# A fused two-block transformer: some low halves on GpSimd, and early loads in a new order

**Profiler page.** One profiled execution on the slowest core, in us unless ns is written; L12 is line 12 of the kernel. 1 busy time (PEld: TensorE's weight loads), 2 busy tenths in 40 slices (PEclk: granted clock), 3 DMA queues, 4 the chain that ended last, 5 costly groups with the idle time before them and its releaser, 6 DMA issues.

```text
span 1292.6 us, 13005 instructions
## 1 busy us (share of the span) xinstructions
PE 985.4 (76%) x5422; PEld 568.8 (44%) x5422; DVE 520.9 (40%) x994; ACT 291.7 (23%) x469; POOL 29.0 (2%) x38
## 2 busy tenths in 40 slices
PE   3898999989999997999977565565555555655585
PEld 3676576877778876878743111011110111111131
DVE  6746689956876986786731000000000000000001
ACT  3532142644344335633321000000000000000000
POOL 0010000000000001001100000000000000000000
PEclk9897799999999998999979777776887887787888
DMA  9956425274677792332599999999999999999996
GB/s 383 426 184 255 163 115 197 77 312 151 272 283 271 300 360 92 131 129 100 224 430 426 429 431 431 430 431 430 430 431 430 430 430 429 431 431 430 431 430 262
DMA packets 41338, 415.54 MB, mean 321 GB/s; under 512 B 4928, under 2 KB 4928, under 8 KB 8000
## 3 DMA queue, kind: packets, MB, share of 16 engines
q1 hardware_dynamic: 38720, 407.33, 76.1%
q10 hardware_dynamic: 2560, 7.39, 1.5%
HBM read 413.65 MB, written 1.05 MB: 321 GB/s over the span
## 4 chain that ended last, share of the span: by engine, by line
PE 46%; DMA 44%; DVE 6%; ACT 3%; issue 1%; POOL 0%; DVEq 0%; SPq 0%
DMA ring<-in_w_egu 28%; DMA ring<-in_w_ed 11%; PE PS L671 8%; PE PS L673 8%; PE PS L672 8%; PE PS L936 4%; PE PS L1315 4%; DMA arena<-in_w_ed 2%; PE PS L566 2%; PE PS L1377 2%; PE PS L809 1%; DMA ring<-in_w_in 1%; DVE ring L1448 1%; PE PS L1371 1%; DMA CT<-in_consts 1%
## 5 line engine op out<-in xcount | busy, mean ns | idle before, releaser
L1315 PE MATMUL PS<-ring,arena 128*32 128x512 f32 (+1 forms) x1152 | 170.3, 725 | 113.1 <-DMA ring<-in_w_egu 112.8
L671 PE MATMUL PS<-ringR,arenaR 128*128 128x512 f32 (+1 forms) x512 | 206.8, 404 | 9.7 <-DVE arenaR L1632 4.1
L673 PE MATMUL PS<-ringR,arenaR 128*128 128x512 f32 (+1 forms) x512 | 203.2, 397 | 0.0
L672 PE MATMUL PS<-ringR,arenaR 128*128 128x512 f32 (+1 forms) x512 | 202.4, 395 | 0.0
L1408 DVE SCALAR_TENSOR_TENSOR arena<-arena,PS 128x256 f32<-128x256 f32 (+2 forms) x68 | 32.9, 497 | 366.7 <-ACT arena L2951 364.9
L1539 DVE TENSOR_TENSOR ringR<-ring,ringR 128x2048 fp32r<-128x2048 f32 (+1 forms) x66 | 148.4, 2253 | 55.4 <-ACT ringR L2490 55.3
L1315 PEld LDWEIGHTS PS<-ring,arena 128*32 128x32 f32 x1152 | 36.2, 128 | 236.2 <-DMA ring<-in_w_egu 176.3
L2490 ACT ACTIVATE ringR<-ring 128x2048 fp32r<-128x2048 f32 (+1 forms) x66 | 123.0, 1886 | 71.8 <-PE PS L673 37.4
L1377 PE MATMUL PS<-ring,arena 128*32 128x512 f32 x512 | 88.6, 828 | 53.9 <-DMA ring<-in_w_ed 53.3
L2951 ACT ACTIVATE arena<-PS 128x512 f32<-128x512 f32 (+1 forms) x12 | 6.7, 561 | 504.1 <-PE PS L1315 504.1
L671 PEld LDWEIGHTS PS<-ringR,arenaR 128*128 128x128 f32 x512 | 96.9, 189 | 33.8 <-DVE arenaR L1632 4.5
(11 more groups left out here) (356 smaller groups left out, 854.6 us busy)
## 6 DMA issues: line engine op xcount, KB each, us to landing
ring<-in_w_egu SPq DMA_DIRECT2D x48, 2048.0 KB, 35.5
ring<-in_w_ed SPq DMA_DIRECT2D x32, 2048.0 KB, 34.8
ring<-in_w_vad SPq DMA_DIRECT2D x40, 1024.0 KB, 7.6
ring<-in_w_egu SPq DMA_DIRECT2D x24, 1536.0 KB, 29.7
arena<-in_w_egu SPq DMA_DIRECT2D x16, 2048.0 KB, 35.7
ring<-in_w_in SPq DMA_DIRECT2D x22, 1024.0 KB, 7.7
ring<-in_w_gu SPq DMA_DIRECT2D x22, 1024.0 KB, 6.4
arena<-in_w_ed SPq DMA_DIRECT2D x11, 2048.0 KB, 32.5
```

The source lines that it names most:

```text
L671: mm(o, xh(k, t), hi[:, c], start=k == 0, stop=False)
L672: mm(o, xh(k, t), s.viewr[:, c], start=False, stop=False)
L673: i = mm(o, xl(k, t), hi[:, c], start=False, stop=k == nk - 1)
L1315: i = mm(PS[32 * ee:32 * ee + 32, b + a_, 0:fw], XEv[:, k, grp, 32 * ee:32 * ee + 32], wv[:, ee, a_, :], start=k == 0, stop=k == 7, tile_p ...
```

**Starting point.**

| what | before |
|---|---|
| median of 3 runs | 1294.34 us (1294.3 to 1294.4) |
| the profiled execution | 1294.55 us |
| its span | 1292.6 us |
| busy: PE, PEld, DVE | 985.4, 568.8, 520.9 us |
| busy: ACT, POOL | 291.7, 29.0 us |
| mean of DMA | 321 GB/s |
| the chain that ended last, by engine | PE 46%, DMA 44%, DVE 6%, ACT 3% |

**Task.**

```python
def first_block(x, c, ...):
    mod = silu(c) @ w_ada + b_ada                      # six rows: shift, scale, gate, twice
    h = rms_norm(x, g_pre_mix) * (1 + sc_m) + sh_m
    y = hybrid_mixer(h, w_in, ...) @ w_out             # "in1", attention, "out1"
    x = x + ga_m * rms_norm(y, g_post_mix)
    h = rms_norm(x, g_pre_ffn) * (1 + sc_f) + sh_f
    return x + ga_f * rms_norm(swiglu(h, w_gate_up, w_down), g_post_ffn)   # "gu", "dn"

def second_block(x, c, ctx, c_ctx, ...):
    mod, mod_c = silu(c) @ w_ada_2 + b_ada_2, silu(c_ctx) @ w_ada_2 + b_ada_2
    states = context_states(rms_norm(ctx, norm1) * (1 + mod_c[1]) + mod_c[0], w_in_2, ...)
    h = rms_norm(x, norm1) * (1 + mod[1]) + mod[0]
    x = x + mod[2] * token_mixer(h, w_in_2, w_out_2, states, ...)   # "in2", GLA and retention, "out2"
    h2 = rms_norm(x, norm2) * (1 + mod[4]) + mod[3]
    x = x + mod[5] * expert_choice_ffn(h2, ...)        # 16 experts
    return rms_norm(x, final_norm)
```

**Patch.** GpSimd, instead of VectorE, subtracts the high half from the weight for in1's slots 1 and 3, and TensorE waits for GpSimd's semaphore there. The parameters, the context input and the row "c2r" are loaded through SyncE's queue, after the weight loads in1 5, in1 7 and ada 27, instead of through ScalarE's. The silu of that row (a tanh on ScalarE, one pass on VectorE) moves from the start to the end of the attention lanes. The ring places 7 and 6 are given to the context later (at x1 and x3 instead of at a28). ScalarE's copies of the gated outputs for out2 also wait for the last slot of in2.

```diff
+CTX_FROM = {5: "a28", 7: "x1", 6: "x3"}
+LOWS_POOL = (1, 3)
...
-        first_ctx = len(ORDER)
+        first_ctx = {x: len(ORDER) + ATT_LOADS.index(k) for x, k in CTX_FROM.items()}
...
-            if n == first_ctx:
-                before_ctx = [holder[x] for x in CTX_PLACES]
-                for x in CTX_PLACES:
+            for x, f in first_ctx.items():
+                if n == f:
+                    before_ctx[x] = holder[x]
                     holder[x] = ("context", None)
...
-                free = range(KEPT) if n >= first_in2 else [x for x in range(NROT) if x not in CTX_PLACES or not first_ctx <= n < last_ctx]
+                free = range(KEPT) if n >= first_in2 else [x for x in range(NROT) if x not in CTX_PLACES or not first_ctx[x] <= n < last_ctx]
...
-                    w.wait_ge(*at(f"v {S} lo", n))
+                    w.wait_ge(*at("g in1 lo" if S == "in1" and n in LOWS_POOL else f"v {S} lo", n))
...
             low("in1", 0)
-            low("in1", 1)
             for _ in vads([2]):
                 pass
             low("in1", 2)
             for _ in vads([6, 3]):
                 pass
-            low("in1", 3)
             low("in1", 4)
...
             low("in1", 7)
-            silu_row(1)
...
             for k in ATT_DVE:
                 next(lanes[k])
+            silu_row(1)
             gate_col(0)
...
-            load("par", PT[:, 64:NPAR], D["params"][:, 64:NPAR])
-            load("ctx", CXv, D["ctx"].rearrange("(t p) d -> p t d", p=128))
-            load("c2r", CB[:, 1024:2048], row("c2r"))
             top_half("in1", 4)
...
-            w.wait_ge(*loaded("c2r"))
-            act(CBT[1], CB[:, 1024:2048], ACT.Tanh, scale=0.5).then_inc(*sig("a cb th", 1))
             load("rlog", rl_, row("rlog"))
...
             for k in ATT_ACT:
                 next(lanes[k])
+            w.wait_ge(*loaded("c2r"))
+            act(CBT[1], CB[:, 1024:2048], ACT.Tanh, scale=0.5).then_inc(*sig("a cb th", 1))
...
                     w.wait_ge(*at("pe gla ot", j))
+                    w.wait_ge(*at("pe in2 slot", len(PLAN["in2"]) - 1))
                     act(rnd(HH5)[:, 512 * j:512 * j + 512], PS[:, j, :], ACT.Copy).then_inc(*sig("a out2 xh", j))
...
                     w.wait_ge(*at("pe ret ot", j - 2))
+                    w.wait_ge(*at("pe in2 slot", len(PLAN["in2"]) - 1))
                     act(rnd(HH6)[:, 512 * j - 1024:512 * j - 512], PS[:, b, :], ACT.Copy).then_inc(*sig("a out2 xh", j))
...
             rstd("nx", dst=st1[:, 2:4], ms=st1[:, 0:2])
+            for n in LOWS_POOL:
+                s = slot("in1", n)
+                w.wait_ge(*s.ready)
+                w.wait_ge(*at("a in1 hi", n))
+                e.tensor_tensor(s.viewr, s.view, high("in1", n), ALU.subtract).then_inc(*sig("g in1 lo", n))
...
+                if k == ("in1", 5):
+                    e.dma_start(PT[:, 64:NPAR], D["params"][:, 64:NPAR]).then_inc(once["par"], 16)
+                if k == ("in1", 7):
+                    e.dma_start(CXv, D["ctx"].rearrange("(t p) d -> p t d", p=128)).then_inc(once["ctx"], 16)
+                if k == ("ada", 27):
+                    e.dma_start(CB[:, 1024:2048], row("c2r")).then_inc(once["c2r"], 16)
```

More of the change, by code:

```diff
@@ L484, in build @@
         turn = {k: n for n, k in enumerate(ORDER)}
+        before_ctx = {}
         PLACE, BEFORE, uses, holder = {}, {}, [0] * (NRAW + NHIGH + NMORE), [None] * (NRAW + NHIGH + NMORE)
@@ L542, in ctx_place @@
         def ctx_place(n):
-            return used(*before_ctx[n])
+            return used(*before_ctx[CTX_PLACES[n]])
         def out_ready(S, g, t):
```

**Effect.** Change in run time: +0.45%.

| | before | after |
|---|---|---|
| median (20 runs each) | 1293.53 us (1291.31 to 1298.37) | 1299.40 us (1291.63 to 1303.32) |
| ratio | 1 | 1.0045, 95% interval 1.0035 to 1.0054 |
| the profiled execution | 1294.55 us | 1295.94 us |

The kernel became 5.9 us slower, 0.45%, and its runs spread wider. The profiled execution of after is the second fastest of its 20, 3.5 us under their median. So its trace shows where time is lost and won, and the sizes come from the medians.

What follows compares the result with a forecast made beforehand. It took the chain to TensorE's fifth slot to bound the start, and expert loads keeping DMA at 430 GB/s to bound the end. Start 0, loads -0.4, silu +0.6, turn +3.8 gave +4.0 us: 1298.3, range 1292.5 to 1303.0.

Steps and rivals of the forecast that it cites:

- the main term: At the turn to the second w_out: two added waits delay the retention transposes and expert loads 3.8 us, whole to the end.
- Two terms ahead of it: Before the turn: the start, counted as 0, and loads with silu, -0.4 + 0.6 us.
- the turn: The passage from the second w_in (in2) to the second w_out (out2), where the two added waits act; +3.8 us.
- the second slot's low half: VectorE's low half for out2, at 620.05 before, was to end at 627.4; TensorE's second out2 slot would start then.
- The start: The first w_in slots, up to TensorE's fifth slot at 52.04: 1.1 us gained against delays at slots two and four, counted 0.
- an earlier weight load: At the start: without the three loads beside it, TensorE's fifth slot can land about 1.1 us earlier.
- its rival with a chance of 0.45: Slow side: GpSimd and VectorE take turns whenever both read two operands, costing 2 to 4 us more, 1301; chance 0.45.
- Its price of 4.5 us for such a pass: At the start: the skill's time for GpSimd's low-half pass; by it the passes would end about when TensorE asks.
- the earlier ring places: Earlier weight loads bring 0.4 us, since the ada products wait on each other and not on loads.
- the moved silu: The silu of the row, moved from the start to the end of the attention lanes, costs about 0.6 us.

**Why the prediction came out right.**

The prediction was 1298.3 us, 4 us slower, with a range of 1292.5 to 1303.0; measured were 1299.4 us, 5.9 us slower. The direction and the main term held. Two terms ahead of it were sized wrong, in opposite directions, and that the sum came so near is in part the luck that they cancel in part.

**The main cause is the wait at the turn, 3.8 us; GpSimd's reading passes are the second, and in the changed kernel they weigh as much.** The prediction said that ScalarE's copies for out2, which had run before in2's last slot ended, would wait for it, and that everything behind them in the programs of ScalarE and VectorE would move back, so that the expert loads would start 3.8 us later and the end with them. With only these two waits added to the kernel before, the time rose by 0.29% (0.19 to 0.39%), 3.8 us; without them the changed kernel fell from 1299.4 to 1294.6 us (5.3 us by the ratios). In the traces the first expert load is issued 16.0 us after the last in2 slot instead of 12.3. It reached the end whole, as said: DMA runs at 430 GB/s from soon after those loads to the end, and in the traces of all eight kernels the end came 661.6 to 662.5 us after the first of them.

Two steps of that account were inexact. By its own terms (618.8 us, some 5 us of VectorE's work, a pass of 2.28) the second slot's low half would have ended at about 626.1 and not at 627.4; with only the waits added VectorE needed 6.0 us for that work, and the low half ended at 627.9. And TensorE did not stand and wait for it. The pause of 2.16 us ahead of out2 was followed by a slow clock. The stretch of out2's first slot in the changed kernel:

```profile
616.00:618.50 2.50, 0.38 (x2) 0.00 (x0) 1.39 (x3) 1.85 (x4) 0.00 (x0) 1.00 0.46 98
618.50:625.50 7.00, 6.96 (x23) 5.57 (x24) 6.86 (x11) 4.11 (x5) 2.17 (x1) 0.76 0.28 117
625.50:631.20 5.70, 5.70 (x26) 4.58 (x25) 5.55 (x13) 1.92 (x1) 1.99 (x2) 1.00 0.00 0
```

The granted clock (third column from the end) was 0.76 there, so the first slot took 7 us where the next took 5.7, and ended just as VectorE finished the second slot's low half, at 625.43. At full clock TensorE would have had to wait those 1.3 us instead.

**The start was not 0.** It was counted as 0: 1.1 us won by an earlier weight load against delays by GpSimd. The win is there to the tenth: with the new loads and VectorE's low halves the fifth slot starts at 50.9 us instead of 52.0. But GpSimd's passes put it off by 3 us, to 53.95, and with VectorE's low halves back the changed kernel fell to 1293.7 us (5.2 us by the ratios). The mechanism was the one that the prediction carried as its rival with a chance of 0.45, at 2 to 4 us and 1301: GpSimd and VectorE take turns when both read two operands. VectorE's pass of 2.28 us took 6.66 us and ended 2.15 us after GpSimd's. When GpSimd was kept as long by passes that only write, VectorE's pass took 2.28 us again, and the time fell to 1293.4 us with the waits still in. The Trainium skill states this ("SBUF — State Buffer", "Who interferes with whom"): the two engines share a pair of ports under an exclusive lock, and a VectorE instruction with two SBUF inputs contends with a GpSimd instruction that reads SBUF, not with one that only writes. These traces agree that the passes exclude each other when both read, and that passes that only write do no harm; the ports themselves no trace shows. Its price of 4.5 us for such a pass ("GPSIMD Engine Reference", 3.1) is near the 4.75 us measured for the pass that did not wait.

**The other loads were perhaps worth more than was counted.** The prediction gave 1.1 us to the earlier weight, 0.4 to the earlier ring places and took 0.6 off for the moved silu, 0.9 us in all. Measured alone, loads, places and silu gain 0.17% (0.06 to 0.28%), 2.3 us; the 0.9 us lies at the edge of that interval. What the sum left out is the clock: in the traces the gap ahead of the fifth slot shrank from 4.1 to 3.1 us, and the stretch behind it from 19.6 to 18.4 us. The silu cost what was said: from VectorE's last attention pass to out1's first matmul with the final pieces it took 3.9 us instead of 3.3.

**How the parts add.** Waits +3.8 us, loads -2.3 us, and GpSimd's low halves +0.7 us (-0.9 to 2.1) alone on the kernel before, but about +2.7 us (0 to 5.6) where the loads are new and the waits are out, and +5.2 us (3.5 to 6.9) where both are in. The last two may be one figure. That the passes cost little with the old loads and more with the new ones is clear of the noise; why is argued. In the kernel before, TensorE's gap ahead of the fifth slot was followed by a slow stretch of clock; behind the later fifth slot TensorE ran at full clock and needed 16.8 us instead of 19.6 for the same slots. With the new loads there was less to win back, and it was not won back each time. Two traces show it, the changed kernel with and without the waits, which run the same program up to the turn. The first matmul of out1 started at 266.30 in the first and at 271.22 in the second. With the same loads and VectorE's low halves it started at 266.91, and in the kernel before at 269.98:

```profile
266.30 0.47 PE L674 MATMUL PS<-ringR,arenaR 128*128 128x512 f32 x1 [0.80 <-DVE arenaR L1525]
```

```profile
271.22 0.47 PE L674 MATMUL PS<-ringR,arenaR 128*128 128x512 f32 x1 [0.80 <-DVE arenaR L1525]
```

So GpSimd's passes cost nothing in one execution and 4.3 us in the other. If the usual execution of the changed kernel starts like the second, it is 1.2 us behind the kernel before at out1 and loses 3.8 us at the turn, 5.0 of the 5.9 us. That it does is not shown, with one trace for each kernel.

**What to carry to other kernels.**

A wait that is added to one engine's copy is priced by all that stands behind the copy in the programs of the engines that work in order, up to the event that starts the next bound stage; here 7 us of waiting on ScalarE became 3.8 us at the end. Work given from VectorE to GpSimd relieves VectorE only if the two do not want SBUF at once: look for two-operand passes of VectorE beside a GpSimd pass that reads, and count GpSimd's whole pass against VectorE. And measure the parts of a change apart: here a gain of 2.3 us sat in the same change as two losses.

**What the runs showed of the hardware.**

A VectorE instruction that waits for GpSimd shows as a long instruction, not as idle time: 6.66 us for a pass of 2.28, and 5.67 us for one of 1.2. Together they add 8.8 us; less the two passes of 2.28 that are gone, that is 4.3 of the 5.5 us by which VectorE's busy time rose while it did less.

The cost of a pause depends on the clock behind it, which differs between executions of the same code. The stretches below (the granted clock is the third column from the end) are from two kernels that are the same up to there: the changed kernel, and then the changed kernel without the waits at the turn. TensorE paused for VectorE's long pass in both (2.87 and 3.43 us). In the first the granted clock was 0.65 in the 12 us around that pause, and it was full behind the fifth slot, whose stretch took 16.7 us. In the second it was full around the pause, 0.72 for 6 us behind the fifth slot, whose stretch took 18.4 us, and lower again ahead of the first context product (0.66 against 0.86), which came at 111.52 us instead of 107.43.

```profile
24.00:36.00 12.00, 9.13 (x23) 6.89 (x23) 11.90 (x10) 3.76 (x2) 4.75 (x1) 0.65 1.01 428
54.00:70.70 16.70, 16.70 (x72) 13.35 (x72) 11.34 (x12) 12.11 (x15) 0.96 (x2) 1.00 0.99 400
99.00:111.00 12.00, 8.53 (x63) 6.48 (x64) 7.27 (x26) 4.89 (x10) 0.00 (x0) 0.86 0.82 322
```

```profile
24.00:36.00 12.00, 8.57 (x30) 6.46 (x29) 11.90 (x10) 3.66 (x2) 4.78 (x1) 1.00 1.01 427
53.80:60.00 6.20, 6.15 (x20) 4.92 (x21) 3.54 (x4) 5.48 (x8) 0.96 (x2) 0.72 1.03 431
60.00:72.20 12.20, 12.20 (x54) 9.67 (x52) 7.99 (x8) 6.95 (x8) 0.00 (x0) 1.00 0.93 361
99.00:111.00 12.00, 8.90 (x74) 6.17 (x66) 5.61 (x19) 3.15 (x8) 0.00 (x0) 0.66 0.96 373
```

The times of the two kernels with GpSimd's reading passes and the new loads spread over 12 us, those of the other five experiments' kernels over 4 to 6 us, and those of the kernel before, in more runs, over 7 us. That the clock makes this spread is not shown.
